# A hybrid decoder step on one core: router logits from the residuals, ranks ahead of most token evictions, first state products one tile on

## The chip, the cores and the metric

One core of one Trainium2 chip runs the whole kernel as one launch. The metric is the device time in microseconds (us); the time before the change is the median of three timed runs. TensorE (PE) multiplies, VectorE (DVE) and ScalarE (ACT) work elementwise and alone read the PSUM banks, GpSimd (POOL) and SyncE (SP) mostly issue DMAs. Each engine runs its own instruction list in order; semaphores tie them together.

## The reference

256 prompt tokens and 8 sample tokens (264 columns, `N`) pass through two layers of width 1024 in fp32. Layer 0 has gated linear attention (HGRN2 and GLA heads) and a dense SwiGLU. Layer 1 has an mLSTM with 4 heads and then a mixture of 8 experts, two per token. Each sub-layer ends in `x = LayerNorm(ALPHA * x + f(x))`. What the change touches:

```python
# mLSTM, samples: one step against a stored state C0 per sample and head
num = ... + w_prev * einsum('bthk,bhkv->bthv', q, C)      # "state products"
# end of layer 1's mixer
x = layernorm(ALPHA * x + mix, ln1_g[1], ln1_b[1])
# router and experts
logits = x @ w_router                                      # (tokens, 8)
top_v, top_i = top_k(logits, 2)
top_w = softmax(top_v)
y = sum_e gate[:, e] * swiglu(x, w1[e], w3[e], w2[e])
```

## The kernel before

Activations lie transposed: `X[128, 8, 264]` holds feature chunk k in `X[:, k, :]`. Large products are split in fp32r: a weight tile of 128x1024 is rounded by ScalarE (`round_tile`, into `whi`) and its rest is made by VectorE (`rest_of_tiles`, into `wlo`), and TensorE makes three products per chunk (`split_product`, lines 628 to 630). Four such tiles are in flight (`NSPLIT`). Products with plain fp32 operands take two records in the trace for each matmul.

PSUM has eight banks. Every product that needs one is a job in the list `jobs`; job n uses bank n % 8, and TensorE waits in `job()` until the bank's former user has been evicted (`freed(name)`). `see(eng, name)` waits for the job's products, `wait_taken` for its eviction. The order on each engine is written out by hand.

Layer 1's mixer runs 24 projection tiles (`T` = TIN1), with the small work of the four heads between them: `key_scores(h)`, `value_turns(h)` (four transposes of value chunks, line 1047), `weighted_values(h)`, `state_products(p)` (line 1114: queries against the stored states of two samples, four 32-row products side by side). `state_products(0)` waits for the stored states and for the gated queries of all four heads (`qk_ready`), the last of which VectorE makes in `gated_qk(IN1[7])`. `value_turns(1)` waits until value chunks 10 and 11 are evicted (`take_values1(2)`, `take_values1(3)`). ScalarE's order there is: `sigmoid(IN1[7])`, `round_tile(TIN1 + 9 + NSPLIT)`, `take_values1(3)`, `take_state_products(0)`, `take_turned_values1(1)`.

The output projection (`out_projection(TOUT1, 4, 2)`) makes eight tiles; VectorE forms the residuals `R[:, k, :]` from them, with an estimate of the mean (`shift_sum`) already taken off. TensorE sums the residuals (`centred_sum`, line 925) and their squares (`square_sum_of`, line 931; line 970 for those added up by VectorE) with a matrix of ones. VectorE makes the variance (line 2334, `nm`), ScalarE its inverse root, VectorE subtracts the mean (`less_mean`) and multiplies (`scale`), ScalarE applies gain and shift (`gained`, into `X`).

Then the router: TensorE spins (`spin`: products whose result is not used), makes the logits from `X` and `wrout` (line 1232), turns the tokens to rows (`turned_tokens`, line 1241, three tiles of tokens `TT` with two banks each) and the logits (line 1248). ScalarE evicts the turned tokens to `xtok`, writes them to memory and takes the exponential for the gates. VectorE finds the top two (`V.max`, `V.max_index`), makes the selection `sel`; TensorE counts ranks (line 1259 and a sum over tokens); VectorE makes the selection matrix `G` and the rounds' count. Then ScalarE loads its table for the experts and rounds four weight granules (`round_granule`, line 1930), VectorE makes their rests (line 2779) and those of the gathered tokens (line 2870), while TensorE gathers the tokens of expert 0 (`gather_first`). The expert loop follows: 8 experts, each with 84 granules.

## Time and profile before

| | |
|---|---|
| timed runs, median (lowest to highest) | 1526.03 us (1525.74 to 1527.14) |
| the profiled execution, its own time | 1524.54 us |
| its span | 1522.7 us |
| granted TensorE clock, mean of the span | 0.995 of full |
| VectorE busy | 1264.1 us, 83% |
| ScalarE busy | 1109.3 us, 73% |
| GpSimd busy | 48.0 us, 3% |
| HBM read and written | 446.24 and 16.98 MB |
| chain that ended last | 86% TensorE, 6% VectorE, 4% ScalarE |

The span is the time from the first to the last instruction in the trace, the execution's own time includes what lies around it (1.84 us). Matmuls are pipelined: the busy time of one includes its drain, so the distance between the starts of neighbours is what they cost. Idle time ahead of an instruction stands in square brackets with what ended it; "issue" is where the profile shows no releaser. The clock is given as a share of 2.4 GHz.

### The profile page before, as it was taken

To read this page: it belongs to the slowest core of one execution; us is meant where nothing else is said; L and a number is where in the kernel's file an instruction comes from. 1 tells how busy PE (TensorE), PEld (TensorE's weight loads), DVE (VectorE), ACT (ScalarE), POOL (GpSimd) and SP (SyncE) were. 2 spreads that over 40 slices of the span, in tenths; PEclk is the share of its full clock that TensorE was granted. 3 is DMA by queue.
4 is the path that set the end of the run, shared out by engine and by line. 5 is a ranking of instruction groups with operands and counts; after the bars stand their busy time and mean duration, and the time that the engine had idled before them with its cause. 6 is when DMAs were issued, how large, how long until landed. Compare 5 with 4: busy or idle time off the path is not lost.

```text
span 1522.7 us, 24199 instructions
## 1 busy us (share of the span) xinstructions
PE 1486.8 (98%) x8496; PEld 1288.0 (85%) x8496; DVE 1264.1 (83%) x1527; ACT 1109.3 (73%) x1407; POOL 48.0 (3%) x75
## 2 busy tenths in 40 slices
PE   8999999999899899999999999999999999999997
PEld 8899899998788788888888888888888888888786
DVE  5636766756767879999999999999999999999997
ACT  6447644445768578788888888788888788788786
POOL 1000000000012000000000000000000000000000
PEclk9999999999999999999999999999999999999999
DMA  9443645575446459999999999999999999999992
GB/s 370 139 150 111 211 177 193 211 289 196 154 138 213 194 208 367 409 366 388 379 364 380 386 379 382 367 387 385 367 388 376 377 385 372 375 385 365 395 367 102
DMA packets 57332, 462.54 MB, mean 304 GB/s; under 512 B 7472, under 2 KB 7720, under 8 KB 25264
## 3 DMA queue, kind: packets, MB, share of 16 engines
q1 hardware_dynamic: 49344, 425.38, 72.3%
q0 software_dynamic: 6000, 26.91, 5.7%
q10 hardware_dynamic: 1920, 9.35, 1.5%
q8 instruction: 42, 0.69, 0.2%
q14 instruction: 26, 0.21, 0.0%
HBM read 446.24 MB, written 16.98 MB: 304 GB/s over the span
## 4 chain that ended last, share of the span: by engine, by line
PE 86%; DVE 6%; ACT 4%; issue 2%; DMA 1%; SPq 0%; DVEq 0%; POOL 0%; ACTq 0%
PE bank L628 27%; PE bank L629 26%; PE bank L630 26%; PE bank L1319 2%; DVE wlo L2779 1%; ACT whi L1434 1%; DMA ring<-in_w_moe 1%; PE bank L786 1%; DVE wlo L2033 0%; DVE state L2616 0%; DMA m<-in_m 0%; ACT X L1636 0%; PE bank L1289 0%; ACT high L1635 0%; PE bank L759 0%
## 5 line engine op out<-in xcount | busy, mean ns | idle before, releaser
L2779 DVE TENSOR_TENSOR wlo<-ring,whi 128x1024 fp32r<-128x1024 f32 x672 | 804.5, 1222 | 65.3 <-ACT whi L1930 29.2
L1930 ACT ACTIVATE whi<-ring 128x1024 fp32r<-128x1024 f32 x672 | 711.0, 1065 | 166.2 <-PE bank L630 158.4
L628 PE MATMUL bank<-whi,high 128*128 128x512 f32 x1344 | 530.9, 395 | 1.5 <-DVE low L2870 1.1
L630 PE MATMUL bank<-whi,low 128*128 128x512 f32 x1344 | 524.0, 390 | 0.0
L629 PE MATMUL bank<-wlo,high 128*128 128x512 f32 x1344 | 523.4, 389 | 0.0
L628 PEld LDWEIGHTS bank<-whi,high 128*128 128x128 f32 x1344 | 252.4, 188 | 54.3 <-DVE wlo L2779 3.0
L630 PEld LDWEIGHTS bank<-whi,low 128*128 128x128 f32 x1344 | 252.3, 188 | 53.5
L629 PEld LDWEIGHTS bank<-wlo,high 128*128 128x128 f32 x1344 | 252.6, 188 | 49.8
L628 PE MATMUL bank<-high,whi 128*128 128x264 f32 x928 | 269.4, 290 | 4.3 <-DVE low L2026 1.7
L629 PE MATMUL bank<-low,whi 128*128 128x264 f32 x928 | 263.8, 284 | 0.0
L630 PE MATMUL bank<-high,wlo 128*128 128x264 f32 x928 | 263.5, 284 | 0.0
L2033 DVE TENSOR_TENSOR wlo<-ring,whi 128x1024 fp32r<-128x1024 f32 x134 | 161.8, 1223 | 92.6 <-ACT whi L1434 87.8
L1434 ACT ACTIVATE whi<-ring 128x1024 fp32r<-128x1024 f32 x134 | 141.6, 1060 | 129.0 <-PE bank L630 119.7
L628 PEld LDWEIGHTS bank<-high,whi 128*128 128x128 f32 x928 | 175.5, 189 | 10.6 <-issue 7.0
L629 PEld LDWEIGHTS bank<-low,whi 128*128 128x128 f32 x928 | 175.7, 189 | 0.3
L630 PEld LDWEIGHTS bank<-high,wlo 128*128 128x128 f32 x928 | 174.8, 188 | 0.0
L1449 ACT ACTIVATE arena<-bank 128x264 f32<-128x264 f32 (+4 forms) x77 | 31.9, 432 | 42.1 <-PE bank L630 36.9
L2402 DVE TENSOR_TENSOR arena<-arena,bank 128x264 f32<-128x264 f32 x22 | 9.4, 428 | 40.0 <-PE bank L630 38.7
L2936 DVE SCALAR_TENSOR_TENSOR arena<-arena,bank 128x512 f32<-128x512 f32 x56 | 41.5, 742 | 0.0
L2941 DVE TENSOR_TENSOR low<-bank,high 128x512 fp32r<-128x512 f32 x56 | 38.2, 682 | 0.0
L1965 ACT ACTIVATE arena<-bank 128x512 f32<-128x512 f32 x56 | 32.6, 583 | 2.3 <-PE bank L630 2.3
L1319 PEld LDWEIGHTS bank<-con,arena 128*128 128x128 f32 x224 | 27.9, 141 | 6.9
(419 smaller groups left out, 1049.2 us busy)
## 6 DMA issues: line engine op xcount, KB each, us to landing
ring<-in_w_moe SPq DMA_DIRECT2D x224, 1536.0 KB, 8.8
ring<-in_w_in SPq DMA_DIRECT2D x24, 1024.0 KB, 5.1
ring<-in_w SPq DMA_DIRECT2D x22, 1024.0 KB, 4.8
ring<-in_w SPq DMA_DIRECT2D x7, 1536.0 KB, 7.5
ring<-in_w_out SPq DMA_DIRECT2D x4, 1536.0 KB, 7.0
arena<-vrows POOLq DMA_DIRECT2D x20, 256.0 KB, 5.0
state<-in_state ACTq DMA_DIRECT2D x1, 4096.0 KB, 16.2
o_Cs<-state POOLq DMA_DIRECT2D x1, 4096.0 KB, 11.7
```

Source lines behind the costliest of these rows:

```text
L628: pe.matmul(out, xh, wh, start=start, stop=False)
L629: pe.matmul(out, xh, wl, start=False, stop=False)
L630: return pe.matmul(out, xl, wh, start=False, stop=stop)
L1319: mm = pe.transpose(bank[TURN_BANK][:, i * P:(i + 1) * P], hb[:, i * P:(i + 1) * P], ident)
L1434: A_(whi[:, g % NSPLIT, :], ring[:, load % RING, part * D:(part + 1) * D], ACT.Copy).then_inc(high_ready, 1)
L1449: return A_(out, see(act, name)[0:rows, 0:n], func, **kw)
L1930: A_(whi[:, g % NSPLIT, :], ring[:, s % RING, (g % 3) * D:(g % 3 + 1) * D], ACT.Copy).then_inc(whi_ready, 1)
L1965: A_(sE, bank[2 * (b % 2)], ACT.Silu).then_inc(silE_ready, 1)
L2033: V.tensor_tensor(wlo[:, g % NSPLIT, :], ring[:, load % RING, part * D:(part + 1) * D], whi[:, g % NSPLIT, :].bitcast(F32), ALU.subtract). ...
L2779: V.tensor_tensor(wlo[:, g % NSPLIT, :], ring[:, s % RING, (g % 3) * D:(g % 3 + 1) * D], whi[:, g % NSPLIT, :].bitcast(F32), ALU.subtract) ...
L2936: V.scalar_tensor_tensor(out=hb, in0=sE, scalar=slot[:, 1:2], in1=bank[2 * (b % 2) + 1], op0=ALU.mult, op1=ALU.mult).then_inc(hb_ready, 1)
L2941: V.tensor_tensor(hTl[:, b % 2].rearrange("p f n -> p (f n)"), bank[TURN_BANK], hTh[:, b % 2].bitcast(F32).rearrange("p f n -> p (f n)"), ...
```

## The change

The logits are linear in the residuals, so they can be had without `X`. With g and b for gain and shift of the layer norm, r the residuals, m their mean and s the inverse root: logits = s * (sum_k (g W)[k] r[k] - m * sum(g W)) + b W.

- VectorE makes `gained_router` = gain times router matrix, and folds its eight chunks to `less_router` (minus their sum), in the place of the gate weights, between `centre(0)` and `tile(13)` of the mixer.
- TensorE makes the bias term b W (`bias_of_logits`) ahead of the last output tile, and the products `logit_sum(k)`: 0 and 1 ahead of the last `centred_sum`, 2 and 3 ahead of the last `square_sum_of`, 4 to 7 behind it; then the product with the mean. The router's products from `X` go.
- VectorE multiplies by the inverse root between its scalings, adds the bias after the turning, and takes the maxima behind its last `scale`. The clearing of `xtok` and `L` and the token numbers move ahead of `layernorm(2)`.
- ScalarE no longer evicts the logits; its gate exponential follows the first token tile in place of the second.
- TensorE makes the ranks behind the first token tile and turns tiles 1 and 2 after them. Of the spins, 6 ahead of the variance and all 16 ahead of the ranks go.
- `state_products(0)` moves behind `sample_value_rows(0)`, one tile on, with its place in `jobs` and its eviction on ScalarE.

```diff
--- before.py
+++ after.py
@@ -179,6 +179,12 @@
         wgate_at = KD * 32 + GPAIR * P + KD * RANK
         wgate_in = early[:, wgate_at:wgate_at + KD * 2 * MH].rearrange("p (k r) -> p k r", k=KD)
         gate_pick = sb("gate_pick", [P, 32 + MH])
+        gate_cols = wgate[:, :, :].rearrange("p k r -> p (k r)")
+        gained_router = gate_cols[:, 0:KD * NE].rearrange("p (k e) -> p k e", k=KD)
+        router_fours = gate_cols[:, 64:96].rearrange("p (k e) -> p k e", k=4)
+        router_pairs = gate_cols[:, 96:112].rearrange("p (k e) -> p k e", k=2)
+        less_router = gate_cols[:, 112:120]
+        router_bias = gate_cols[:, 120:128]
         half_pick = sb("half_pick", [P, 2, 2 * MH])
         state = in_arena("state", [P, STATE], F32, ARENA - STATE)
         arena = in_arena("arena", [P, ARENA], F32, 0)
@@ -436,7 +442,7 @@
             jobs += [("h1", f), ("h3", f)]
         jobs += [("mix", 1, j) for j in range(KD)] + [("mean", 1), ("var", 1)]
         behind1 = {3: ["gg"], 4: ["gs"], 5: [("vt1", 0)], 7: ["acol", "fw", ("bc", 0), ("bc", 1)], 8: [("kt1", 0), ("sc1", 0)],
-                   9: [("kt1", 1), ("sc1", 1), ("ns", 0), ("vt1", 1)], 10: [("en", 0), ("num", 0), ("den", 0), ("vs1", 0)], 11: [("C", 0), ("ns", 1)],
+                   9: [("kt1", 1), ("sc1", 1), ("vt1", 1)], 10: [("en", 0), ("num", 0), ("den", 0), ("vs1", 0), ("ns", 0)], 11: [("C", 0), ("ns", 1)],
                    12: [("en", 1), ("num", 1), ("den", 1)], 13: [("hm", 0), ("bc", 2), ("tns", 0)],
                    14: [("kt1", 2), ("sc1", 2), ("C", 1)], 15: [("vt1", 2), ("ns", 2), ("hv", 0)],
                    16: [("en", 2), ("num", 2), ("den", 2), ("vs1", 1)], 17: [("bc", 3), ("kt1", 3), ("sc1", 3), ("hm", 1)],
@@ -446,7 +452,7 @@
         for s in range(24):
             jobs += [("y", IN1[s])] + behind1.get(s, [])
         jobs += [("mix", 2, j) for j in range(KD)] + [("mean", 2), ("var", 2)]
-        jobs += ["lgT", ("xt", 0, 0), ("xt", 0, 1), "lg"] + [("xt", t, a) for t in range(1, 3) for a in range(2)] + ["rank"]
+        jobs += ["lgT", "lg", ("xt", 0, 0), ("xt", 0, 1)] + ["rank"] + [("xt", t, a) for t in range(1, 3) for a in range(2)]
         J = {n: i for i, n in enumerate(jobs)}
         NJOB = len(jobs)
         assert len(J) == NJOB
@@ -940,6 +946,21 @@
                 pe.wait_ge(shifted, n + 1)
                 job(("var", n))
 
+            logits = bank[J["lgT"] % 8]
+
+            def bias_of_logits():
+
+                pe.wait_ge(bank_free[J["lgT"] % 8], J["lgT"] // 8)
+                for k in range(KD):
+                    pe.matmul(logits[:, N:N + NE], bc(vec_("ln1b1", k), [P, P]), wrout[:, k, :], start=(k == 0), stop=(k == KD - 1))
+
+            def logit_sum(k):
+
+                pe.wait_ge(r_ready, KD * 2 + k + 1)
+                if k < 2:
+                    pe.wait_ge(shifted, 3)
+                pe.matmul(logits[0:NE, 0:N], gained_router[:, k, :], R[:, k, :], start=(k == 0), stop=False)
+
             def out_projection(first, stage, n):
 
                 if n == 2:
@@ -954,6 +975,8 @@
                 projection(first + 3, first + KD - 1, stage)
                 g = first + KD - 1
                 out = job(tiles[g][2])[:, 0:N]
+                if n == 2:
+                    bias_of_logits()
                 open_sums(n)
                 open_square_sums(n)
                 pe.wait_ge(low_ready, g + 1)
@@ -968,8 +991,17 @@
                 done(mm)
                 pe.wait_ge(sqsum_ready, n + 1)
                 pe.matmul(bank[J[("var", n)] % 8][:, 0:N], ones, SQ[:, 0, :], start=True, stop=False)
+                if n == 2:
+                    logit_sum(0)
+                    logit_sum(1)
                 done(centred_sum(n, 7))
+                if n == 2:
+                    logit_sum(2)
+                    logit_sum(3)
                 done(square_sum_of(n, 7, stop=True))
+                if n == 2:
+                    for k in range(4, KD):
+                        logit_sum(k)
 
             def last_square_sums():
 
@@ -1163,13 +1195,13 @@
             key_scores(0)
             projection(T + 9, T + 10, 3)
             key_scores(1)
-            pe.wait_ge(state1_loaded, 16)
-            pe.wait_ge(qk_ready, max(QK1.index(h) for h in range(MH)) + 1)
-            state_products(0)
             value_turns(1)
             projection(T + 10, T + 11, 3)
             weighted_values(0)
             sample_value_rows(0)
+            pe.wait_ge(state1_loaded, 16)
+            pe.wait_ge(qk_ready, max(QK1.index(h) for h in range(MH)) + 1)
+            state_products(0)
             projection(T + 11, T + 12, 3)
             final_state(0)
             state_products(1)
@@ -1220,16 +1252,16 @@
             out_projection(TOUT1, 4, 2)
 
 
-            out = job("lgT")
-            spin(out[:, 0:N], 6, Xh[:, 0, 0:P], Xh[:, 1, :])
-            pe.wait_ge(var_ready, 3)
+            job("lgT")
+            wait_taken(pe, ("mean", 2))
+            done(pe.matmul(logits[0:NE, 0:N], less_router, SQ[:, 3, :], start=False, stop=True))
+            out = job("lg")
             spin(out[:, 0:N], 5, Xh[:, 0, 0:P], Xh[:, 1, :])
             pe.wait_ge(rstd_ready, 3)
             spin(out[:, 0:N], 5, Xh[:, 0, 0:P], Xh[:, 1, :])
-            out = out[0:NE, 0:N]
-            for k in range(KD):
-                pe.wait_ge(x_ready, 2 * KD + k + 1)
-                mm = pe.matmul(out, wrout[:, k, :], X[:, k, :], start=(k == 0), stop=(k == KD - 1))
+            pe.wait_ge(lgT_ready, 1)
+            for t, (t0, n) in enumerate(TT):
+                mm = pe.transpose(out[0:n, t * NE:(t + 1) * NE], logitsT[:, t0:t0 + n], ident[0:NE, 0:NE])
             done(mm)
 
             def turned_tokens(t):
@@ -1238,27 +1270,20 @@
                 for a in range(2):
                     out = job(("xt", t, a))
                     for i in range(4):
+                        pe.wait_ge(x_ready, 2 * KD + 4 * a + i + 1)
                         mm = pe.transpose(out[0:n, i * P:(i + 1) * P], X[:, 4 * a + i, t0:t0 + n], ident)
                     done(mm)
 
             turned_tokens(0)
-            pe.wait_ge(lgT_ready, 1)
-            out = job("lg")
-            for t, (t0, n) in enumerate(TT):
-                mm = pe.transpose(out[0:n, t * NE:(t + 1) * NE], logitsT[:, t0:t0 + n], ident[0:NE, 0:NE])
-            done(mm)
-            turned_tokens(1)
-            turned_tokens(2)
             out = job("rank")
-            spin(out[:, 0:N], 10, Xh[:, 0, 0:P], Xh[:, 1, :])
-            pe.wait_ge(route1, 1)
-            spin(out[:, 0:N], 6, Xh[:, 0, 0:P], Xh[:, 1, :])
             pe.wait_ge(sel_ready, 1)
             for t in range(3):
                 for s in range(t + 1):
                     mm = pe.matmul(out[:, t * NE:(t + 1) * NE], con_("before") if s == t else ones, sel[:, s, :],
                                    start=(s == 0), stop=(s == t))
             done(product(out[:, 3 * NE:4 * NE], lambda c: ones, lambda c: sel[:, c, :], 3))
+            turned_tokens(1)
+            turned_tokens(2)
 
             def wait_bank(b):
 
@@ -1835,12 +1860,12 @@
             sigmoid(IN1[7])
             round_tile(TIN1 + 9 + NSPLIT)
             take_values1(3)
-            take_state_products(0)
             take_turned_values1(1)
             round_tile(TIN1 + 10 + NSPLIT)
             tap(IN1[10])
             size_of_sum(0)
             take_sample_values1(0)
+            take_state_products(0)
             round_tile(TIN1 + 11 + NSPLIT)
             take_values1(4)
             sigmoid(IN1[10])
@@ -1929,9 +1954,6 @@
                     act.wait_ge(granule_used, j * GPJ + (g + 1))
                 A_(whi[:, g % NSPLIT, :], ring[:, s % RING, (g % 3) * D:(g % 3 + 1) * D], ACT.Copy).then_inc(whi_ready, 1)
 
-            take("lgT", logitsT, ACT.Copy, rows=NE).then_inc(lgT_ready, 1)
-            act.wait_ge(lgT_ready, 1)
-            act.nop().then_inc(freed("lgT"), 1)
             wait_layer1_stored(act)
             act.wait_ge(cnew_ready, NHALF)
             for t, (t0, n) in enumerate(TT):
@@ -1943,7 +1965,7 @@
                 for a in range(2):
                     act.nop().then_inc(freed(("xt", t, a)), 1)
                 act.dma_start(xrows[t0:t0 + n], xtok[0:n, t, :]).then_inc(rows_stored, 16)
-                if t == 1:
+                if t == 0:
                     act.wait_ge(route1, 1)
                     A_(w12[:, 0, :], w12[:, 0, :], ACT.Exp).then_inc(route2, 1)
             nc.scalar.preload_act_table_set("silu_and_others")
@@ -2343,6 +2365,9 @@
                 own.wait()
                 dve.wait_ge(rstd_ready, n + 1)
                 scale(n, 0)
+                if n == 2:
+                    V.tensor_tensor(logitsT, see(dve, "lgT")[0:NE, 0:N], nm[0:NE], ALU.mult).then_inc(lgT_ready, 1)
+                    own.start(V.tensor_copy(router_bias, see(dve, "lgT")[:, N:N + NE]))
                 scale(n, 1)
                 scale(n, 2)
                 if n < 2:
@@ -2354,11 +2379,25 @@
                 scale(n, 3)
                 if n < 2:
                     rest_of_x(n, 2)
+                else:
+                    dve.wait_ge(lgT_ready, 1)
+                    dve.nop().then_inc(freed("lgT"), 1)
+                    logits = see(dve, "lg")
+                    own.start(V.tensor_tensor(L[:, 0:2, :], logits[:, 0:2 * NE].rearrange("p (t e) -> p t e", t=2),
+                                              bc(router_bias.unsqueeze(1), [P, 2, NE]), ALU.add))
+                    own.start(V.tensor_tensor(L[0:NS, 2, :], logits[0:NS, 2 * NE:3 * NE], router_bias[0:NS], ALU.add))
+                    filled_at = own.n
                 own.start(less_mean(n, 6))
                 if n < 2:
                     rest_of_x(n, 3)
                 own.wait()
                 scale(n, 4)
+                if n == 2:
+                    own.until(filled_at)
+                    dve.nop().then_inc(freed("lg"), 1)
+                    for t in range(3):
+                        own.start(V.max(mx[:, t, :], L[:, t, :]))
+                    own.wait()
                 if n < 2:
                     rest_of_x(n, 4)
                     rest_of_x(n, 5)
@@ -2713,6 +2752,11 @@
             tile(12)
             quotient(1)
             centre(0)
+            own.settle(V.tensor_tensor(gained_router, wrout[:], bc(vec_("ln1g1", 0, KD).unsqueeze(2), [P, KD, NE]), ALU.mult))
+            own.settle(V.tensor_tensor(router_fours, gained_router[:, 0:4, :], gained_router[:, 4:8, :], ALU.add))
+            own.settle(V.tensor_tensor(router_pairs, router_fours[:, 0:2, :], router_fours[:, 2:4, :], ALU.add))
+            own.settle(V.scalar_tensor_tensor(out=less_router, in0=router_pairs[:, 0, :], scalar=-1.0, in1=router_pairs[:, 1, :],
+                                              op0=ALU.mult, op1=ALU.subtract))
             tile(13)
             convolutions(IN1[13])
             arguments(2)
@@ -2769,32 +2813,23 @@
             out_tile(2, 5, states=(15, 16))
             out_tile(2, 6)
             out_tile(2, 7)
-            layernorm(2)
-            dve.wait_ge(x_ready, KD * 3)
-
-            def rest_of_granule(j, g):
-
-                s = NL + g // 3
-                dve.wait_ge(whi_ready, j * GPJ + (g + 1))
-                V.tensor_tensor(wlo[:, g % NSPLIT, :], ring[:, s % RING, (g % 3) * D:(g % 3 + 1) * D],
-                                whi[:, g % NSPLIT, :].bitcast(F32), ALU.subtract).then_inc(wlo_ready, 1)
-
             wait_layer1_stored(dve)
-            own.settle(V.memset(xtok[:, 2, :], 0.0))
-            dve.nop().then_inc(tail_cleared, 1)
+            own.start(V.memset(xtok[:, 2, :], 0.0))
             dve.wait_ge(token_ready, 4)
             own.start(V.memset(L, 0.0))
             for t, (t0, n) in enumerate(TT):
                 own.start(V.tensor_scalar(picked[:, t, 0:1], token[:, 0:1], float(t0 - N), None, ALU.add))
             own.wait()
-            out = see(dve, "lg")
-            own.start(V.tensor_copy(L[:, 0:2, :], out[:, 0:2 * NE].rearrange("p (t e) -> p t e", t=2)))
-            own.start(V.tensor_copy(L[0:NS, 2, :], out[0:NS, 2 * NE:3 * NE]))
-            own.wait()
-            dve.nop().then_inc(freed("lg"), 1)
-            for t in range(3):
-                own.start(V.max(mx[:, t, :], L[:, t, :]))
-            own.wait()
+            dve.nop().then_inc(tail_cleared, 1)
+            layernorm(2)
+
+            def rest_of_granule(j, g):
+
+                s = NL + g // 3
+                dve.wait_ge(whi_ready, j * GPJ + (g + 1))
+                V.tensor_tensor(wlo[:, g % NSPLIT, :], ring[:, s % RING, (g % 3) * D:(g % 3 + 1) * D],
+                                whi[:, g % NSPLIT, :].bitcast(F32), ALU.subtract).then_inc(wlo_ready, 1)
+
             for t in range(3):
                 own.start(V.max_index(idx[:, t, :], mx[:, t, :], L[:, t, :]))
             V.tensor_tensor(w12[:, 0, :], mx[:, :, 1], mx[:, :, 0], ALU.subtract).then_inc(route1, 1)
```

## Rows read from the trace of the kernel before

**Rows 1.** The page: busy time, share of the span and instructions of TensorE.

```profile
PE 1486.8 (98%) x8496; PEld 1288.0 (85%) x8496; DVE 1264.1 (83%) x1527; ACT 1109.3 (73%) x1407; POOL 48.0 (3%) x75
```

**Rows 2.** Stretches on TensorE: length, busy us (instructions), clock, DMA share, GB/s.

```profile
407.90:411.00 3.10, 0.43 (x3) 1.00 0.01 3
411.00:412.20 1.20, 0.00 (x1) 0.57 0.00 0
...
412.20:414.80 2.60, 2.60 (x12) 0.50 0.95 277
...
414.80:418.00 3.20, 3.20 (x16) 0.50 1.02 413
418.00:422.40 4.40, 4.40 (x31) 1.00 0.04 16
...
533.40:536.40 3.00, 3.00 (x28) 1.00 0.04 15
...
1517.00:1519.00 2.00, 0.00 (x0) 0.52 0.13 49
```

**Rows 3.** Time line of TensorE, layer 1: start, us, instruction [idle before it].

```profile
412.20 1.93 PE L1114 MATMUL bank<-state,arena 128*32 128x512 f32 x8 [3.87 <-issue]
...
426.67 1.07 PE L1114 MATMUL bank<-state,arena 128*32 128x512 f32 x8
```

**Rows 4.** Time line of VectorE in the same stretch and two tiles behind.

```profile
411.66 0.43 DVE L2481 TENSOR_TENSOR arena<-arena 128x264 f32<-128x264 f32 x1 [0.35 <-ACT arena L1713]
...
442.69 1.22 DVE L2033 TENSOR_TENSOR wlo<-ring,whi 128x1024 fp32r<-128x1024 f32 x1 [0.86 <-ACT whi L1434]
```

**Rows 5.** Time line of ScalarE in the same stretch: the eviction of value chunk 11.

```profile
412.48 0.37 ACT L1449 ACTIVATE SQ<-bank 128x264 f32<-128x264 f32 x1
```

**Rows 6.** Time line of TensorE from the last output tile to the experts.

```profile
519.86 0.36 PE L628 MATMUL bank<-high,whi 128*128 128x264 f32 x1 [1.65 <-issue]
...
523.28 0.61 PE L970 MATMUL bank<-SQ,con 128*128 128x264 f32 x2
524.03 0.71 PE L925 MATMUL bank<-R,con 128*128 128x264 f32 x2
...
528.69 2.11 PE L1232 MATMUL bank<-X,wrout 128*8 128x264 f32 x8 [1.04 <-ACT X L1636]
...
533.41 1.09 PE L1241 MATMUL bank<-con,X 128*128 128x128 f32 x8
...
538.43 1.40 PE L1259 MATMUL bank<-arena,con 128*128 128x8 f32 x12
...
540.36 2.19 PE L649 MATMUL bank<-high 128*128 128x264 f32 x16
...
549.64 0.50 PE L628 MATMUL bank<-whi,high 128*128 128x512 f32 x1 [1.07 <-DVE low L2870]
```

**Rows 7.** Time line of VectorE in the same stretch.

```profile
525.28 0.43 DVE L2334 SCALAR_TENSOR_TENSOR nm<-bank,SQ 128x264 f32<-128x264 f32 x1 [1.30 <-PE bank L931]
...
530.97 0.71 DVE L2322 TENSOR_TENSOR R<-R,nm 128x528 f32<-128x528 f32 x1
...
535.58 0.09 DVE L2799 MATCH_VALUE_LOAD idx<-arena 128x8 f32 x1
...
536.87 0.23 DVE L2808 TENSOR_SCALAR arena<-arena,con 128x8 f32<-128x8 f32 x1
...
540.54 0.18 DVE L2819 TENSOR_SCALAR arena<-bank 128x24 f32<-128x24 f32 x1 [1.45 <-PE bank L623]
...
543.78 4.61 DVE L2779 TENSOR_TENSOR wlo<-ring,whi 128x1024 fp32r<-128x1024 f32 x4
```

**Rows 8.** Time line of ScalarE in the same stretch.

```profile
534.25 1.08 ACT L1449 ACTIVATE arena<-bank 128x512 f32<-128x512 f32 x2 [0.35 <-PE bank L1241]
...
535.90 1.09 ACT L1449 ACTIVATE arena<-bank 128x512 f32<-128x512 f32 x2 [0.56 <-PE bank L1241]
...
537.54 0.21 ACT L1948 ACTIVATE arena<-arena 128x3 f32<-128x3 f32 x1 [0.56 <-ACT arena L1449]
...
539.45 1.28 ACT L1949 ACT_TABLE_LOAD   x1 [0.74 <-ACT arena L1449]
540.74 3.91 ACT L1930 ACTIVATE whi<-ring 128x1024 fp32r<-128x1024 f32 x4
```

More of the change, by code:

```diff
@@ L2771, in _ @@
             out_tile(2, 7)
+            wait_layer1_stored(dve)
+            own.start(V.memset(xtok[:, 2, :], 0.0))
+            dve.wait_ge(token_ready, 4)
+            own.start(V.memset(L, 0.0))
+            for t, (t0, n) in enumerate(TT):
+                own.start(V.tensor_scalar(picked[:, t, 0:1], token[:, 0:1], float(t0 - N), None, ALU.add))
+            own.wait()
+            dve.nop().then_inc(tail_cleared, 1)
             layernorm(2)
-            dve.wait_ge(x_ready, KD * 3)
             def rest_of_granule(j, g):
```

6 lines of the change are left out of this document (removed).

## The prediction

> **What bounds the kernel now.** I read the busy shares first, then the waits of TensorE, then the time lines of the two stretches that the change touches. TensorE is busy for 98% of the span [rows 1], and in the long expert loop behind 550 us it hardly waits at all. So a change can only pay, or cost, where TensorE stands still ahead of that loop, and what it wins or loses there is carried to the end one for one.
>
> Two such places are touched. The first is in layer 1: before the first state products (line 1114) TensorE is idle for 3.87 us, the longest wait of the run [rows 3]. What ends it is the gated query of head 3, a VectorE product that starts at 411.66 and takes 0.43 [rows 4]. The wait has a second price: with no matmul running, TensorE's granted clock falls from 2.4 to 1.2 GHz shortly before work returns, and it stays at the lower level until 418.0 [rows 2]. The same eight products take 1.93 us there and 1.07 us at the full clock [rows 3].
>
> The second place is the hand-over from layer 1 to the experts, from 523 to 550 us. Its chain runs: last residual, variance (525.28), scaling of the residuals (last one from 530.97 to 531.68), router logits on TensorE, top two on VectorE (535.58), selection (last piece from 536.87 to 537.10), ranks on TensorE, their use on VectorE (540.54), and the four weight roundings of VectorE from 543.78 on [rows 6, 7]. In parallel ScalarE evicts the turned tokens, loads a table and makes the high halves, from 540.74 on [rows 8]. The experts start at 549.64 [rows 6]. The two chains are close: VectorE begins its low halves at 543.78 and the first high half is there at about 541.8 (540.74 and a quarter of 3.91). ScalarE thus has 2.0 us to spare, no more.
>
> **Part A, the state products moved by one tile.** TensorE goes from the key scores of head 1 straight to the turned values of head 1 and then the next projection tile. But the turned values need value tile 11 evicted, and in ScalarE's order that eviction stands behind the last sigmoid and one weight rounding: it starts at 412.48 and takes 0.37 [rows 5]. The diff leaves it there. So the wait does not go; its end moves from 412.20 to about 412.95, which is 0.75 later. The work behind it up to the next tile is the same, only in another order. If the clock returns at the same moment (418.0) the later start loses 0.75 us of half speed, about 0.4; if it returns as long after the resumption as before, 0.75. I take **+0.6**, with ends 0.2 and 1.5 (the clock's return could fall earlier or later). What is moved on ScalarE, one eviction, lands in idle time ahead of a rounding that waits for TensorE anyway. The bank rotation shifts by one between the two places; the banks that are asked for have been released by then.
>
> **Part B, four small VectorE products that fold gain into the router matrix.** They are up to 64 columns wide; the nearest rows take about 0.2 us (128x8 and 128x24) [rows 7], so 0.8 in all. One tile later VectorE sits idle for 0.86 us waiting for ScalarE [rows 4]: **0**. Without that cover it would be 0.8.
>
> **Part C, the bias of the logits.** Eight plain fp32 products with 8 moving columns, 16 records. The rank products are of that form and take 1.40 us for 12 [rows 6], so 1.9 us. They stand where TensorE is idle for 1.65 us before the last output tile [rows 6]. **+0.2** remain (ends 0 and 0.5).
>
> **Part D, the logit sums beside the variance.** The router's eight products took 2.11 us for four [rows 6], so about 0.5 each. Two now stand ahead of the last sum of the mean and two more ahead of the last square sum, all on the way to the variance: 2.0 us. Between the square-sum product at 523.28 and the mean's sum at 524.03 TensorE had 0.25 to spare. So VectorE's variance step moves from 525.28 by 0.2 + 2.0 - 0.25 = 1.95; I take **+1.9**, to 527.2. The remaining four sums and the mean's correction (2.5 us) run beside the root and the subtraction of the mean and end at about 529.6, just as VectorE has scaled its first residual; no wait. The clearing of the token tile and the small set-up of VectorE move ahead of the variance, into its wait of 1.30 us [rows 7] which is now over 3 us: hidden.
>
> VectorE's scaling then gains four small operations (logits times the root, a copy, two additions into L), 0.7 us. The last scaling ends at 531.68 + 1.9 + 0.7 = 534.3. The maxima (0.3) follow at once, and the search for the indices starts at 534.6 in place of 535.58 [rows 7]: **1.0 us earlier**. The selection is ready at 536.1 in place of 537.1. The ranks had been held by sixteen idle spins until 538.43 [rows 6]; these go, so they start at 536.2. The gate exponential ran at 537.54 [rows 8], and now follows the first token tile at about 537.1. VectorE's use of ranks and gates moves from 540.54 to about 538.9. On VectorE's chain the change gives 1.6 us.
>
> **What is late next.** The tokens' second and third tiles are now turned behind the ranks. The ranks take 1.93 us (538.43 to the spins at 540.36), so their turning starts at 538.1, and from its start to the first eviction is 0.84 (533.41 to 534.25) [rows 6, 8]: the second tile's eviction starts at 539.0, not 535.90. From there to the first high half ScalarE took 540.74 - 535.90 = 4.84, less 0.12 for the exponential between [rows 8]. So the high halves start at 539.0 + 4.7 = 543.7, the first is ready at 544.7, and VectorE, free at 542.2, waits for it. Its four low halves start at 544.75 in place of 543.78. The gather starts some 0.2 later and stays hidden. The experts start **1.0 us later** if TensorE keeps its clock (ends 0.5 and 1.4).
>
> **The clock.** From 530.8 (end of the spins and of the logits' turning) to 536.2 (ranks), TensorE has only eight single transposes, each as its residual arrives: about 1 us of work in 5.4. Before the change this stretch was filled with router products, transposes and spins, and the clock stayed at 1.00 [rows 2]. The trace has two falls: one after 3 us with no matmul, and one about 2 us after the last matmul of the run [rows 2]. No gap here would be longer than about 1 us, but the work between is thin. I take the fall as the likelier. Then ranks (1.93 us) run at half clock, and by the 1.93 to 1.07 of the state products cost 1.4 more, and the turning of the second tile 0.4 more; ScalarE's chain shifts by both: **+1.8**, together +2.8 (ends 2.2 and 3.8).
>
> The Trainium skill ("TensorE: Matmul & The Clock Gate", Part 4: PE-mode transpose) says that transposes do not count as busy for the clock like other matmuls. By that the fall would be near certain, and the sum is the one with +1.8. The trace disagrees in part: from 533.40 to 536.40 nothing but transposes ran and the clock held [rows 2].
>
> **Sum.** A +0.6, B 0, C and D with the clock's fall +2.8: **+3.4 us**. The profiled execution took 1524.54 us (span 1522.7), so 1527.9 by it; the median of the timed runs is 1526.03, 1.5 above it, and my number is for that median: **1529.4 us**.
>
> **Cases.**
> 1. Forecast, 0.46: the waits change places, ScalarE's evictions become the bound, and the clock falls ahead of the ranks. 1529.4, own range 1528.2 to 1530.8. It counts as slower from 3.05 us on, that is from 2.45 in the hand-over.
> 2. Rival, 0.36: the same, but the clock holds, as single transposes keep it up. 0.6 + 1.0: 1527.6. For it: no gap over 1 us. Against: the thin work.
> 3. Rival, 0.06, clearly slower: TensorE waits between the end of the gather and the experts' first product for 1.07 us [rows 6], which becomes 2 or more; if the clock falls there as well, the first 5 to 6 us of the experts run at half speed, another 2.5: 1532.
> 4. Rival, 0.07: the first wait does go (the turned values find their tile evicted), and with it the half clock until 418.0: -3.9 and half of 5.8, against +1 to +2.8 behind: 1520 to 1522. Against it stands ScalarE's eviction at 412.48 [rows 5].
> 5. Rival, 0.05: ScalarE is not the bound in the hand-over, and VectorE's 1.6 us arrive: 0.6 - 1.6: 1525.0.
>
> A measurement of this kernel can tell about 0.2% (3.05 us) from no change. Case 1 puts some 0.30 of its 0.46 above 1529.1, case 3 all: slower 0.36. Faster by that: case 4 and a little for what I have not seen, 0.09. Within: 0.55. The range 1526.2 to 1530.9 leaves out cases 3 to 5.
>
> **What the changed profile should show.** A wait of about 4.6 us before the turned values at line 1047 (ended by ScalarE's eviction) and none before line 1114; the state products at about 1.07 us instead of 1.93. The variance step 1.9 us later against the last output tile. The index search about 1 us earlier, ranks some 2 us earlier, but ScalarE's table load and high halves about 3 us later or more, and VectorE's low halves idle before them, released by ScalarE. Granted clock 0.50 somewhere between 533 and 542 in case 1, 1.00 in case 2. The forecast is wrong if the value eviction does not end the first wait, or if VectorE's low halves start at once after its scalar work.

## The result, and the profile after

| | before | after |
|---|---|---|
| timed runs of one session, median (lowest to highest), six each | 1525.85 us (1523.47 to 1527.14) | 1531.53 us (1529.76 to 1532.11) |
| ratio, 95% interval | | 1.0037 [1.0027, 1.0047] |
| the profiled execution, its own time | 1524.54 us | 1532.11 us |
| its span, granted clock | 1522.7 us, 0.995 | 1530.3 us, 0.990 |

The change costs 5.7 us (0.37%; by the ratio's interval 4.1 to 7.2 us). The forecast was 1529.4, its range ended at 1530.9.

The page of after, busy time by engine:

```profile
PE 1494.9 (98%) x8492; PEld 1295.0 (85%) x8492; DVE 1265.5 (83%) x1533; ACT 1109.6 (73%) x1406; POOL 48.3 (3%) x75
```

TensorE has four instructions fewer than before and is busy for 8.1 us more [rows 1]: work ran longer, and the granted clock is lower. The time line of TensorE in after (start, us, instruction, idle before it and its releaser):

```profile
415.74 0.63 PE L1079 MATMUL bank<-con,SQ 128*128 128x128 f32 x4 [4.20 <-issue]
...
423.94 1.07 PE L1146 MATMUL bank<-state,arena 128*32 128x512 f32 x8
...
520.63 1.85 PE L955 MATMUL bank<-wrout,vec 128*128 128x8 f32 x16
...
522.70 0.36 PE L634 MATMUL bank<-high,whi 128*128 128x264 f32 x1 [0.22 <-issue]
...
528.29 1.06 PE L962 MATMUL bank<-R,wgate 128*8 128x264 f32 x4
...
538.95 2.70 PE L1282 MATMUL bank<-arena,con 128*128 128x8 f32 x12 [0.31 <-DVEq L2844]
...
542.78 3.65 PE L1274 MATMUL bank<-con,X 128*128 128x128 f32 x16
546.09 2.34 PE L655 MATMUL bank<-high 128*128 128x264 f32 x16
...
556.08 0.50 PE L634 MATMUL bank<-whi,high 128*128 128x512 f32 x1 [1.73 <-DVE low L2905]
```

VectorE in after:

```profile
530.03 0.43 DVE L2356 SCALAR_TENSOR_TENSOR nm<-bank,SQ 128x264 f32<-128x264 f32 x1 [1.51 <-PE bank L937]
...
537.22 0.09 DVE L2834 MATCH_VALUE_LOAD idx<-arena 128x8 f32 x1
...
542.97 0.18 DVE L2854 TENSOR_SCALAR arena<-bank 128x24 f32<-128x24 f32 x1 [1.58 <-PE bank L629]
...
550.19 4.63 DVE L2830 TENSOR_TENSOR wlo<-ring,whi 128x1024 fp32r<-128x1024 f32 x4 [3.93 <-ACT whi L1955]
```

ScalarE in after:

```profile
415.27 0.37 ACT L1474 ACTIVATE SQ<-bank 128x264 f32<-128x264 f32 x1
...
543.91 0.60 ACT L1474 ACTIVATE arena<-bank 128x512 f32<-128x512 f32 x1 [3.87 <-PE bank L1274]
...
547.81 1.28 ACT L1971 ACT_TABLE_LOAD   x1 [0.75 <-ACT arena L1474]
549.10 3.90 ACT L1955 ACTIVATE whi<-ring 128x1024 fp32r<-128x1024 f32 x4
```

And stretches on TensorE in after (length, busy us with instructions, granted clock, DMA share, GB/s):

```profile
411.60:415.70 4.10, 0.00 (x0) 1.00 0.12 13
415.70:416.10 0.40, 0.36 (x4) 1.00 0.81 195
416.20:419.90 3.70, 3.70 (x21) 0.57 1.02 397
...
531.00:534.00 3.00, 3.00 (x20) 1.00 0.00 0
534.00:536.10 2.10, 1.17 (x4) 1.00 0.00 0
536.20:539.00 2.80, 1.89 (x5) 0.50 0.03 6
539.00:542.70 3.70, 3.70 (x18) 0.50 0.35 142
542.80:546.10 3.30, 3.30 (x18) 0.50 0.00 0
546.50:554.30 7.80, 7.80 (x70) 1.00 0.19 66
554.40:556.00 1.60, 0.00 (x0) 1.00 0.81 184
556.70:559.90 3.20, 3.20 (x9) 0.50 0.74 315
561.00:563.00 2.00, 2.00 (x10) 1.00 0.00 0
```

To compare traces whose starts differ I count from M, the start of TensorE's last product ahead of the gap before the last output tile, first in before, then in after:

```profile
517.93 0.28 PE L630 MATMUL bank<-high,wlo 128*128 128x264 f32 x1
...
520.51 0.28 PE L636 MATMUL bank<-high,wlo 128*128 128x264 f32 x1
```

All in us; in before the clock never falls in this stretch.

| from M to | before | after | difference | forecast |
|---|---|---|---|---|
| variance step (VectorE) | 7.35 | 9.52 | +2.17 | +1.9 |
| index search (VectorE) | 17.65 | 16.71 | -0.94 | -1.0 |
| ranks (TensorE) | 20.50 | 18.44 | -2.06 | -2.2 |
| use of the ranks (VectorE) | 22.61 | 22.46 | -0.15 | -0.2 |
| first low half (VectorE) | 25.85 | 29.68 | +3.83 | +2.8 |
| experts' first product | 31.71 | 35.57 | +3.86 | +2.8 |

The forecast is that of case 1, with its half clock. Read down the last columns: up to the start of the ranks every step lies within 0.3 of the forecast. Then the half clock comes in. Twelve rank products take 2.70 where they took 1.40 [rows 6], sixteen transposes 3.65, and 0.50 is granted from 536.2 to about 546.4. The low halves wait 3.93 for ScalarE, which before did not keep them waiting at all [rows 7]. And behind the 1.73 us wait ahead of the experts the clock falls a second time, until 560. From the experts' first product to ScalarE's first eviction of their hidden values, the eviction in before and then in after:

```profile
561.83 0.59 ACT L1965 ACTIVATE arena<-bank 128x512 f32<-128x512 f32 x1
...
569.91 0.59 ACT L1987 ACTIVATE arena<-bank 128x512 f32<-128x512 f32 x1
```

569.91 - 556.08 = 13.83 in after, and 561.83 - 549.64 = 12.19 in before: **+1.64**. Behind M the trace of after thus loses 3.86 + 1.64 = 5.5 us. In layer 1, from the start of the long wait to M, it takes 108.97 where before takes 109.60 (408.33 to 517.93). Ahead of that wait this execution was already 3.2 us behind (411.54 against 408.33), in code that the change does not touch. Most of that is there within the first 28 us of the span: one and the same product of layer 0 starts at 24.5 in before and 27.3 in after, and between 23.4 and 27.4 in the other traces. So it is chance of this execution, and the two profiled times lie 7.6 apart where the medians lie 5.7.

### The profile page after: what moved, and what is told of

It reads as the page before. It is cut to its first block, busy times and chain, and to the rows that moved or that the text cites. A ratio compares the mean times of both kernels' runs of the same rounds, so it can differ in the third digit from the quotient of the medians.

```text
span 1530.3 us, 24204 instructions
## 1 busy us (share of the span) xinstructions
PE 1494.9 (98%) x8492; PEld 1295.0 (85%) x8492; DVE 1265.5 (83%) x1533; ACT 1109.6 (73%) x1406; POOL 48.3 (3%) x75
## 4 chain that ended last, share of the span: by engine, by line
PE 87%; DVE 6%; ACT 3%; issue 2%; DMA 1%; SPq 0%; ACTq 0%; DVEq 0%; POOL 0%
PE bank L634 27%; PE bank L636 26%; PE bank L635 26%; PE bank L1344 2%; DVE wlo L2830 1%; DMA ring<-in_w_moe 1%; ACT whi L1459 1%; PE bank L792 1%; DVE wlo L2055 0%; DMA m<-in_m 0%; DVE state L2655 0%; PE bank L1314 0%; ACT X L1661 0%; ACT high L1660 0%; PE bank L629 0%
```

## The experiments

My theory after seeing this names three separate costs. The wait of the state products only changed its place. The order (sums ahead of the variance, ScalarE's evictions behind the ranks) costs about 1 us at full clock. The clock costs the rest, at two places. Rival: the order itself is worth 4 us and the clock only follows it.

### Each half alone

e1 is before with only the state products moved (their place in `jobs` and their eviction on ScalarE move with them); e2 is after with that move undone. Shown is TensorE's part of e1.

```diff
...
             key_scores(1)
-            state_products(0)
             value_turns(1)
...
             sample_value_rows(0)
+            state_products(0)
             projection(T + 11, T + 12, 3)
```

> The kernel before with only the state products moved by one tile. Theory: the wait only changes its place and its end comes 0.7 us later, which the shifted half-clock stretch gives back or not: 1525.0 to 1527.5, that is -0.8 to +1.6 us against before; the hand-over is untouched. Rival (the move is a part of the loss of 5.7 us): +2 us or more. Rival (the first wait goes): -3 us or less.

> The changed kernel with the state products at their old place. Theory: the whole loss sits in the hand-over from layer 1 to the experts: +4.5 to +6.5 us against before, and the granted clock falls ahead of the ranks and again at the experts' start. Rival (moved state products cost): clearly less than the 5.7 us of the whole change, +3.5 or less.

Measured: e1 1526.15 (1524.13 to 1529.15) beside 1524.99, ratio 1.0012 [1.0003, 1.0022]; e2 1529.38 (1526.43 to 1533.31), ratio 1.0033 [1.0021, 1.0046]. By medians +1.2 and +4.4, together 5.6 of the 5.7. That they add up so well is partly luck, as e2's median falls between two groups of times (below). e1 lies in its expected range, e2 just under its own (+4.5 to +6.5). TensorE in e1:

```profile
413.75 1.09 PE L1047 MATMUL bank<-con,SQ 128*128 128x128 f32 x4 [4.62 <-issue]
...
422.98 1.06 PE L1114 MATMUL bank<-state,arena 128*32 128x512 f32 x8
```

The longest wait of the run did not go; it grew from 3.87 to 4.62, and the four transposes pay the half clock that the state products paid before. The move alone is no gain. From the wait's start to M e1 takes 110.42, 0.82 more than before.

In e2 the clock fell at a further place. Stretches on TensorE:

```profile
519.60:522.00 2.40, 2.19 (x21) 1.00 0.53 222
522.20:525.60 3.40, 3.40 (x17) 0.52 0.76 328
539.20:545.20 6.00, 5.86 (x28) 0.50 0.22 87
```

The first holds the bias products (8 moving columns) in the gap; the clock falls right behind them, in the last output tile. In after it did not (522.70 to 526.00 at 1.00). The times of e2 lie in two groups, six from 1526.4 to 1528.2 with a mean clock of 0.992 or 0.993 and six from 1530.6 to 1533.3 with 0.987 to 0.990; the traced one is of the second. That this fall is what parts them is likely, but only that one was traced.

### The clock held

e3 is after with idle products put where the clock was lost; e12 has only the last of them, six products (twelve records) in the wait ahead of the experts.

```diff
...
                     for i in range(4):
+                        if t == 0:
+                            spin(rank_bank[:, 0:N], 3, Xh[:, 0, 0:P], Xh[:, 1, :])
                         pe.wait_ge(x_ready, 2 * KD + 4 * a + i + 1)
...
             out = job("rank")
+            spin(out[:, 0:N], 3, Xh[:, 0, 0:P], Xh[:, 1, :])
             pe.wait_ge(sel_ready, 1)
...
             pick(0, FIRST_SLOT_BANK)
+            for _ in range(6):
+                pe.matmul(bank[4][:, 0:P], ones, ident, start=True, stop=True)
```

> The changed kernel with idle products added: three ahead of each turning of the first token tile and of the ranks, six small ones behind the first pick. Theory (the half clock is most of the loss: 2.2 us in ranks and turning, 1.9 at the experts' start): the clock stays at 1.00 from 520 us on and the time is +1.0 to +2.5 us against before, what is left being the later variance and ScalarE's evictions. Rival (order alone, the clock matters little because other engines are the bound): +4.5 to +6 us although the clock stays up.

> The changed kernel with only the six small products behind the first pick. Theory (two separate falls of the clock, the one at the experts' start costs 1.4 to 1.6 us): the clock still falls ahead of the ranks, the experts start as late as in the changed kernel, but at the full clock; +3 to +4.5 us against before. Rival (six small products do not hold the clock, or the fall there costs nothing): +5 to +6 us.

Measured: e3 1527.75 (1525.25 to 1528.54) beside 1524.99, ratio 1.0022 [1.0012, 1.0031]; e12 1528.92 (1527.89 to 1531.56) beside 1524.78, ratio 1.003 [1.0019, 1.0041]. By medians e3 is at +2.8, a little over its expected +1.0 to +2.5, and e12 at +4.1, inside its range. Stretches of TensorE in e3, then in e12:

```profile
536.00:539.00 3.00, 2.71 (x22) 1.00 0.00 0
539.00:546.00 7.00, 6.42 (x56) 1.00 0.41 155
...
554.00:558.00 4.00, 4.00 (x20) 1.00 0.40 169
```

```profile
536.50:546.00 9.50, 8.51 (x36) 0.50 0.14 57
547.00:554.00 7.00, 7.00 (x64) 1.00 0.19 67
554.80:556.00 1.20, 1.20 (x12) 1.00 0.77 195
556.50:560.00 3.50, 3.50 (x15) 1.00 0.82 348
```

With the clock held, the experts start at M + 32.83 in e3: the order costs 32.83 - 31.71 = **1.12**, and the half clock 35.57 - 32.83 = **2.74**. Experts' first product to first eviction is 12.19 in e3, as in before, and 12.22 in e12, whose start stayed at M + 35.56: the second fall costs **1.6** by itself, and twelve records in the wait, 1.2 us of work, prevent it. By the medians e12 gains 1.5 on after (+4.1 for +5.7), which agrees. The rival falls: the same order with the clock kept loses 1.1, not 4.

What made the wait ahead of the experts long is the order, and not the first fall of the clock. In e3 the last product of `gather_first` and the pick behind it ends at 550.78, and the experts start at:

```profile
552.61 0.50 PE L634 MATMUL bank<-whi,high 128*128 128x512 f32 x1 [0.39 <-DVE low L2913]
```

That is 1.83 later (filled but for 0.39 by the idle products), beside 1.73 in after and 1.07 in before.

By the medians the clock is worth less than by the traces: e3 is 2.8 us above its before, after was 5.7 above, a difference of 2.9 against 4.4. The two intervals, [4.1, 7.2] and [1.8, 4.7] us, allow both.

### Tokens ahead of the ranks again

e4 is after with token tiles 1 and 2 turned ahead of the ranks (and so in `jobs`), so that ScalarE gets its evictions early.

```diff
...
-            turned_tokens(0)
+            for t in range(3):
+                turned_tokens(t)
             out = job("rank")
...
-            turned_tokens(1)
-            turned_tokens(2)
```

> The changed kernel with the second and third token tile turned ahead of the ranks, as before the change. Theory (ScalarE's evictions behind the ranks are the bound of the hand-over): its table load comes 4 to 5 us earlier and the experts start 2.5 to 3.5 us earlier than in the changed kernel, so +1 to +3.5 us against before, with the clock still falling somewhere. Rival (the late variance and the slow ranks bound it): less than 1 us gained, +5 us against before.

Measured: 1529.16 (1527.31 to 1531.27) beside 1524.99, ratio 1.0027 [1.0014, 1.0039]. ScalarE's table load came 4.4 us earlier (M + 22.94), yet the experts started at M + 35.88. I had expected them 2.5 to 3.5 earlier, and missed. TensorE in e4:

```profile
536.91 4.39 PE L1274 MATMUL bank<-con,X 128*128 128x128 f32 x18 [0.53 <-ACT X L1660]
541.09 2.57 PE L1283 MATMUL bank<-arena,con 128*128 128x8 f32 x12
...
544.79 3.87 PE L655 MATMUL bank<-high 128*128 128x264 f32 x16
...
555.64 0.50 PE L634 MATMUL bank<-whi,high 128*128 128x512 f32 x1 [0.85 <-DVE low L2904]
```

All of that ran at 0.50, until about 549: 18 transposes 4.39, the rank products 2.57, and the sixteen records of spins behind them 3.87 (in after 2.34). The ranks started 2.9 later than in after, so VectorE became the bound in place of ScalarE. One cause was taken away, and another filled its place: sixteen more transposes ahead of the ranks, at half clock. Something was gained all the same. The wait ahead of the experts is 0.85 here in place of 1.73, the clock does not fall behind it (1.00 from 553 to 557), and from the experts' first product to the first eviction is 12.19, as in before. So the second fall is gone, and by the medians e4 is 1.5 below after (+4.2 for +5.7).

### Sums in the gap; then everything together

e5 is e3 with sums 0 to 3 made in the gap ahead of the last output tile, where the bias stood, and the bias behind the logits, off the way to the variance. e6 is e5 with e4's order as well. Not shown are e3's idle products, the bank of the bias and VectorE's copy of it.

```diff
...
                 if n == 2:
-                    bias_of_logits()
+                    for k in range(4):
+                        logit_sum(k)
...
-                    logit_sum(0)
-                    logit_sum(1)
                 done(centred_sum(n, 7))
-                    logit_sum(2)
-                    logit_sum(3)
                 done(square_sum_of(n, 7, stop=True))
```

> The kernel with the clock held (idle products added), and the logit sums 0 to 3 ahead of the last output tile, where TensorE waits anyway, the bias behind the logits, so that nothing but the sum of squares stands ahead of the variance. Theory (the four sums ahead of the variance cost 1.9 to 2.3 us): the variance step and the experts' start come 1.6 to 2.2 us earlier than with the clock held alone; +0.3 to +1.5 us against before. Rival (ScalarE's evictions hang on the ranks, not on the variance): less than 0.7 us gained.

> As the kernel with the sums moved and the clock held, and the second and third token tile turned ahead of the ranks. Theory (three costs, all in the hand-over: variance, clock, evictions behind ranks): with all three taken away the experts start 1.5 to 2.5 us earlier after the last output tile than in the kernel before; with the moved state products still in it -1.5 to +0.5 us against before. Rival (the eviction order costs nothing once the clock is held): the same time as with the sums moved.

Measured, beside 1524.66: e5 1526.92, ratio 1.0008 [0.9999, 1.0018] (one of its eleven runs, at 6978.68, stands apart, has no explanation here and is not in the ratio); e6 1525.51 (1523.39 to 1527.34), ratio 1.0002 [0.9993, 1.0011]. The variance comes at M + 8.22 in both, 1.3 earlier than in e3; the experts start at M + 31.79 in e5 (1.04 earlier than e3) and M + 30.49 in e6 (1.30 more). I had expected more: 1.6 to 2.2 earlier in e5, and in e6 1.5 to 2.5 earlier than in before, where it is 1.2; by the medians both lie above their ranges too (+2.3 and +0.9). A part of what is missing is on VectorE. The clearing of the token tile, which the change put ahead of the variance, was hidden as long as the sums were late. In e5 TensorE's last square sum ends at 528.17, and VectorE, still clearing, makes the variance only at 528.87. So the four sums on the way to the variance cost 1.0 at the end of the chain, ScalarE's evictions behind the ranks another 1.3. With both gone and the clock held the router part at last gains, 31.71 - 30.49 = 1.2 us by the trace. Part A's cost (0.8 in the traces of e1 and e6) takes most of that back, and e6 is level with before.

### The spins ahead of the ranks

e9 is before without its sixteen spins there.

```diff
             out = job("rank")
-            spin(out[:, 0:N], 10, Xh[:, 0, 0:P], Xh[:, 1, :])
-            pe.wait_ge(route1, 1)
-            spin(out[:, 0:N], 6, Xh[:, 0, 0:P], Xh[:, 1, :])
             pe.wait_ge(sel_ready, 1)
```

> The kernel before without the sixteen idle products ahead of the ranks. Theory (these, not the selection, held the ranks, and ScalarE has 2 us to spare behind them): ranks start 1.0 to 1.3 us earlier and the experts 0.8 to 1.3 us earlier if the clock holds: -1.3 to -0.3 us against before. Rival (they hold the clock): the granted clock falls in the hand-over and the time is +1 to +3 us.

Measured: 1523.71 (1521.53 to 1525.71) beside 1524.66, ratio 0.9989 [0.998, 0.9998], as expected. TensorE, then two stretches of it:

```profile
539.20 1.48 PE L1256 MATMUL bank<-arena,con 128*128 128x8 f32 x12 [0.66 <-DVEq L2806]
```

```profile
535.00:539.00 4.00, 3.54 (x29) 1.00 0.21 84
539.00:541.00 2.00, 1.80 (x17) 1.00 0.82 332
```

Ranks at M + 19.39 instead of 20.50, experts at M + 30.67, 1.04 earlier. In the old order the spins only held the ranks back, and without them the clock stays. So it isn't their removal alone that lost the clock in after: there the router's products from `X` and 16 of the 24 transposes had left this stretch too. Which of these was needed to lose it no run tells apart.

### The eviction that the first wait hangs on

e8 is e1 with the eviction of value chunk 11 moved ahead of the last sigmoid; e11 has that alone, on before. Shown is ScalarE's list.

```diff
...
+            take_values1(3)
             sigmoid(IN1[7])
             round_tile(TIN1 + 9 + NSPLIT)
-            take_values1(3)
```

> The kernel before with the state products moved one tile on, and the eviction of value chunk 11 moved on ScalarE ahead of the last sigmoid and weight rounding. Theory (the moved wait is held by that eviction alone): TensorE waits 1.5 to 2.5 us in place of 4.6, the clock does not fall there, and the time is -3.5 to -5.5 us against before. Rival (something behind, the gated query or the weighted values, ends the wait next): not more than -1.5 us.

> The kernel before with the eviction of value chunk 11 ahead of the last sigmoid alone, the state products at their old place. Theory (the first wait is that of the state products for the gated query, not of the turned values): 0 to +0.8 us against before, since the sigmoid and the gated query come 0.3 us later. Rival (the eviction itself pays): -2 us or less.

Measured: e8 1521.55 (1519.17 to 1522.59) beside 1524.66, ratio 0.9974 [0.9963, 0.9985]; e11 1525.24 (1521.79 to 1527.48) beside 1524.78, ratio 1.0003 [0.9994, 1.0012]. TensorE in e8, ScalarE in e8, and TensorE in e11:

```profile
410.72 0.63 PE L1047 MATMUL bank<-con,SQ 128*128 128x128 f32 x4 [1.90 <-issue]
```

```profile
410.23 0.39 ACT L1449 ACTIVATE SQ<-bank 128x264 f32<-128x264 f32 x1 [0.18 <-ACT arena L1745]
```

```profile
412.71 1.94 PE L1114 MATMUL bank<-state,arena 128*32 128x512 f32 x8 [3.87 <-issue]
```

The eviction stands at 410.23 in place of 412.48 [rows 5], and the wait falls to 1.90. From the wait's start to M e8 takes 106.70 where before takes 109.60, -2.9; timed -3.1 by the medians and -4.0 by the ratio. I had expected -3.5 to -5.5 and no fall of the clock; it fell, to 0.50 from 412.00 to 415.30. Neither edit does it alone: the state products hang on the gated query, the turned values on the eviction.

### Both ends

e7 is e6 with that eviction forward. e10 is before with the state products moved, the eviction forward and no spins ahead of the ranks; its router is untouched.

```diff
 # e7: e6 and
+            take_values1(3)
             sigmoid(IN1[7])
...
 # e10: before, the edits of e1, e8 and e9
```

> The kernel with sums moved, tokens ahead of the ranks and the clock held, and the eviction of value chunk 11 ahead of the last sigmoid. Theory (the pieces add up): hand-over 1.2 us shorter than before, layer 1 about 2.9 us shorter, so -3 to -5 us against before. Rival: no more than the eviction alone brings.

> The kernel before with the state products moved, the eviction of value chunk 11 ahead of the last sigmoid, and without the sixteen idle products ahead of the ranks; the router is untouched. Theory: -2.9 in layer 1 and -1.0 in the hand-over, -4 to -5.5 us against before. Rival (the half clock returns in the hand-over without the idle products): -2 us or less.

Measured, beside 1524.78: e7 1520.58 (1519.6 to 1522.94), ratio 0.9974 [0.9964, 0.9983]; e10 1520.49 (1518.09 to 1523.62), ratio 0.9972 [0.9959, 0.9984]. TensorE and stretches of it in e10:

```profile
411.48 0.63 PE L1047 MATMUL bank<-con,SQ 128*128 128x128 f32 x4 [1.47 <-issue]
```

```profile
411.00:414.00 3.00, 2.52 (x21) 1.00 0.17 22
414.00:418.00 4.00, 4.00 (x27) 1.00 0.94 368
```

Here the clock does not fall behind the shortened wait at all, nor in e7: from the wait's start to M they take 104.74 and 104.72, where e8 with the same code on TensorE and ScalarE there took 106.70. So about 2 us of that difference is the clock of the execution, and not an edit. Both are 4.2 to 4.3 us below before, as expected. The experts start at M + 30.47 in e7 and at M + 30.64 in e10: the whole rework of the router, with its order put right and its clock held, is worth 0.2 us over taking sixteen spins out of the old one, and by the times nothing that can be told. That is so for the version built. In e7 the index search stands at M + 15.54, 2.1 earlier than in e10, yet the ranks start only 0.2 earlier (M + 19.14 for 19.37): TensorE is still at its transposes and the idle products between them. Whether fewer of these would keep the clock and free the ranks was not tried. e10, which moves two steps and drops the spins, is as good as the best of all with the smaller edit, and the version to keep.

## Why the prediction was wrong at its edge

- **Part A, +0.6 (ends 0.2 and 1.5): the mechanism held, the size is loose.** The wait changed places and the eviction ended it (415.27 and 0.37, then the turned values at 415.74), as e8 shows too. Where the clock falls and returns differs between executions: from the wait's start to M is +0.8 in the trace of e1 and -0.6, outside the ends, in that of after; timed alone the move costs +1.2.
- **Part B, 0, and part C, +0.2: held.** With part B in it and the state products at their old place, e2 takes 109.75 from the wait's start to M, where before takes 109.60. M to the last output tile is 522.70 - 520.51 = 2.19 against 1.93: +0.26.
- **Part D: held.** The variance came 2.17 later (said 1.9), the index search 0.94 earlier (said 1.0), the ranks 2.06 earlier (said 2.2).
- **What is late next: held.** ScalarE's evictions behind the ranks became the bound; with the clock kept the experts start 1.12 later (said 1.0, ends 0.5 and 1.4).
- **The clock ahead of the ranks, +1.8: the first term that was mis-sized.** It measured 2.74. I let the half clock hold for the ranks and a part of the second tile's turning. It held for 10.2 us: rank products, their sum and all sixteen transposes. The ranks and their use alone grew by 1.9 (538.95 to 542.97 is 4.02, before 2.11 [rows 6, 7]) where I had 1.4. The rest is the turning behind them, where I had 0.4: from its start to the first eviction is 1.13 where before has 0.84, and from that eviction to the table load 3.90 for 3.55. The total of +2.8 (ends 2.2 and 3.8) measured 3.86.
- **Case 3, 0.06: the step that failed.** The sum put the clock's fall at the experts' start at nothing. I set it up as a case of its own beside the forecast, on the condition that the wait there becomes 2 or more. But the forecast's own terms (experts 1.0 later, gather 0.2 later) lengthen that wait of 1.07 to 1.9. It measured 1.73 in after and 1.83 in e3, and the clock fell behind 1.73. It cost 1.64, and e12, which fills the wait, takes that cost away. Its price in the prediction was 2.5. With this term at its measured size the sum would have been 0.6 + 2.8 + 1.6 = 5.0 and the time 1531.0; with the term for the ranks at its 2.74 too, about 1532. The measured 1531.5 lies between, so the two terms account for the miss within what part A and the executions leave open.
- **Case 2** is the order of e3 (which needed idle products to keep the clock), at 1.1 in the hand-over and 2.8 us timed (said 1.6). **Case 4** needed an edit that the diff did not have. e8 makes it, and the gain ahead of M is 2.9 by the trace, where the case had 3.9 and half of 5.8: the wait shrinks to 1.90 and a half clock of 3.3 stays. Where it stays away, in e7 and e10, the gain is 4.9. **Case 5** is told wrong by the 3.93 us that VectorE waited for ScalarE.
- On the Trainium skill ("TensorE: Matmul & The Clock Gate", Part 4: PE-mode transpose), which says that transposes don't count as busy for the clock as other matmuls do, I held the trace of before against the page. The runs do not decide it. In after 3.30 us of nothing but transposes ran at 0.50 (542.80 to 546.10), and 4.39 us in e4, which fits the page. But in before TensorE was busy for all of the 5.80 us from 412.20 to 418.00, mostly with other products, and had 0.50 throughout as well [rows 2]. And a high clock outlasted 3 us of transposes there [rows 2]. By the page I had called the fall ahead of the ranks near certain, and it came; whether for the transposes or for the thin work, no run separates.

## What to carry to other kernels

Before a step is moved, ask what its new first instruction waits for: that was another engine's eviction, and moving it too turned +1.2 into -3.1 us by the medians. Work that "only" fills TensorE's time, spins, products of another form, transposes, may carry the clock; when an edit takes it away, price the fall, here 10.2 us long. Then look at every wait that the new order lengthens, and price a fall behind it in the same case and not in one beside it: ahead of the experts 1.07 us of wait cost no clock, 1.73 did. And take out what holds a chain back (here sixteen spins, 1.0 us) before reworking the chain: the rework as built was worth 0.2 more.

## What the runs showed of the hardware

- A full queue did not bring the clock back. In after TensorE was busy for 3.70 of 3.70 us with rank products (8 moving columns), and then for 3.30 of 3.30 with transposes, at 1.2 GHz throughout. Full products can meet the same: in before 5.80 of 5.80 us at 0.50, most of them state products and products of 264 columns [rows 2]. In after the clock rose to 2.4 GHz about when the spins (264 moving columns, from 546.09) began. In e4 it stayed low through 3.87 us of such spins as well, so the form of the work isn't all of it; what is stays open.
- It fell in thin work, behind waits of 0.63 us and less: 1.17 us of transposes in 2.10 (534.00 to 536.10 in after), at 1.00, and 0.50 right behind them. In e9, 3.54 of 4.00 us busy kept it.
- A fall can come behind a wait and not in it: 4.10 us without a product at 1.00 in after, the first four transposes at 1.00, and then 0.57 in the mean of 416.20 to 419.90; before, 1.20 us at 0.57 still inside the wait [rows 2]. A wait of 1.90 in e8 and one of 1.73 in after were followed by a fall, one of 1.47 in e10, one of 0.85 in e4 and the 1.65 ahead of the last output tile in before [rows 6] were not.
